# Gate columns and row of maxima of the last two tiles of a Hymba layer: spread by TensorE in two PSUM banks, before carried through DRAM

## What was changed

For tiles 14 and 15 (`SPREAD`) the store to DRAM and the two loads are gone. TensorE transposes the columns and multiplies the row of maxima with a broadcast of the identity's columns, as for tiles 0 to 3, but into the two banks of the mixer: both are put into `M_SEQ` between the numerators (`n23`) and the state products (`c01`, `c23`) of the tile before. VectorE copies the columns out (`late_columns`), ScalarE makes `Dt` and `RB` straight from the bank. Its `decays` of these tiles moves to the front: in pass 13 from behind the eviction of `v` to ahead of that of `q`, in pass 14 from behind `mixt` to ahead of `cb`.

```diff
--- before.py
+++ after.py
@@ -26,6 +26,7 @@
 M_SEQ = [('cl', SAMP), ('rb', SAMP), ('ds', SAMP), ('c01', SAMP), ('c23', SAMP), ('qk', SAMP), ('n1', SAMP),
          ('den', SAMP)]
 EARLY = 4
+SPREAD = (14, 15)
 T0_SEQ = [('xn', SAMP), ('xn', 0), ('xn', 1), ('xn', 2)]
 T1_SEQ = [('kT', SAMP)]
 C0_SLOTS = range(3, 11)
@@ -39,7 +40,8 @@
     A_SEQ += ([('out0', SAMP), ('out1', SAMP), ('pool', _t)] if _s else []) + ([('k', _n), ('v', _n)] if _in else [])
     A_SEQ += [('c0', _t - 3)] if _t in C0_SLOTS else []
     A_SEQ += ([('o', _n)] if _in else []) + [('out0', _t), ('out1', _t)]
-    M_SEQ += [(_w, _t) for _w in ('qk', 'n01', 'n23', 'c01', 'c23')] + ([('nv', SAMP), ('nt', SAMP)] if _t == S_SLOT - 1 else [])
+    M_SEQ += [(_w, _t) for _w in ('qk', 'n01', 'n23')] + ([('cl', _t + 1), ('rb', _t + 1)] if _t + 1 in SPREAD else []) + \
+             [(_w, _t) for _w in ('c01', 'c23')] + ([('nv', SAMP), ('nt', SAMP)] if _t == S_SLOT - 1 else [])
     T0_SEQ += [('xn', _n), ('x2', _t - 1)] if _t in LATE_TR else []
     T0_SEQ += [('xn', _t + 3)] if _t + 1 not in LATE_TR and _t + 3 < NT else []
     T0_SEQ += [('x2', SAMP)] if _s else []
@@ -447,6 +449,9 @@
                 if t == SAMP:
                     free_m('cl', t)
                     filled_m(columns_by_pe(m_bank('cl', t), rowsS, 80), 'cl', t)
+                elif t in SPREAD:
+                    free_m('cl', t)
+                    filled_m(columns_by_pe(m_bank('cl', t), rowsP, 128), 'cl', t)
                 else:
                     if t >= 1:
                         te.wait_ge(S('cl_drained'), t)
@@ -457,6 +462,9 @@
                 if t == SAMP:
                     free_m('rb', t)
                     filled_m(spread_by_pe(m_bank('rb', t), rowsS, 64), 'rb', t)
+                elif t in SPREAD:
+                    free_m('rb', t)
+                    filled_m(spread_by_pe(m_bank('rb', t), rowsP, 128), 'rb', t)
                 else:
                     if t >= 1:
                         te.wait_ge(S('rb_drained'), t)
@@ -601,7 +609,7 @@
                         gates(n)
                     fill(t, 'g')
                     numerators(t)
-                    if t + 1 < EARLY:
+                    if t + 1 < EARLY or t + 1 in SPREAD:
                         row_columns(t + 1)
                         row_spread(t + 1)
                 if n < NT:
@@ -820,6 +828,10 @@
                 if t < EARLY:
                     se.wait_ge(S('rb_filled'), t + 1)
                     se.wait_ge(S('cl_drained'), t + 1)
+                elif t in SPREAD:
+                    m_filled('rb', t)
+                    n = NM[('cl', t)]
+                    se.wait_ge(S('m%d_drained' % (n % 2)), n // 2 + 1)
                 else:
                     se.wait_ge(S('rb'), 16 * (t - EARLY + 1))
                     se.wait_ge(S('cl%d' % (t % 3)), 16 * ((t - EARLY) // 3 + 1))
@@ -837,6 +849,15 @@
                     for h in range(4):
                         ins = A(Dt[:, h, :], PU[1][:, h * 128:(h + 1) * 128], AF.Exp, scale=-1.0, bias=c[:, h:h + 1])
                     ins.then_inc(S('rb_drained'), 1)
+                    A(dec[t % 2][:], RB[:, :, 127], AF.Copy)._wait_ge(S('act'), seen).then_inc(S('inter'), 1)
+                elif t in SPREAD:
+                    se.wait_ge(S('qs_ready'), t)
+                    bank = m_bank('rb', t)
+                    own(A(RB[:], h4(bank[:]), AF.Exp, scale=-1.0))
+                    seen = own.n
+                    for h in range(4):
+                        ins = A(Dt[:, h, :], bank[:, h * 128:(h + 1) * 128], AF.Exp, scale=-1.0, bias=c[:, h:h + 1])
+                    m_drained(ins, 'rb', t)
                     A(dec[t % 2][:], RB[:, :, 127], AF.Copy)._wait_ge(S('act'), seen).then_inc(S('inter'), 1)
                 else:
                     for h in range(4):
@@ -965,12 +986,10 @@
                     cb(t + 1)
                 if n < NT:
                     v_evict(n)
-                if EARLY <= t + 1 < NT - 1:
+                if EARLY <= t + 1 < NT and t + 1 not in SPREAD:
                     decays(t + 1)
                 fill(t, 'k')
                 mixt(t)
-                if t + 1 == NT - 1:
-                    decays(t + 1)
                 if t == S_SLOT - 1:
                     m_filled('nt', SAMP)
                     c = NA[('c0', 7)]
@@ -1161,8 +1180,10 @@
                 gate(stt(rows[:, LF_, :], g_[32:36, 0, :], 0.0, g_[32:36, 1, :], ALU.min, ALU.subtract), 'LF', t)
                 gate(after_gate(ve.tensor_tensor_scan(out=fm[:, 0, :], data0=rows[:, LF_, :], data1=zeros4, initial=Fc,
                                                       op0=ALU.add, op1=ALU.add)), 'FF', t)
-                if t > EARLY:
+                if EARLY < t < SPREAD[0] + 1:
                     ve.wait_ge(S('rows_out'), 16 * (t - EARLY))
+                if t - 1 in SPREAD:
+                    m_filled('rb', t - 1)
                 gate(after_gate(tt(rows[:, AA_, :], g_[0:4, 0, :], fm[:, 0, :], ALU.subtract)), 'AA', t)
                 gate(after_gate(ve.tensor_tensor_scan(out=fm[:, 1, :], data0=rows[:, AA_, :], data1=rows[:, AA_, :], initial=Mc,
                                                       op0=ALU.max, op1=ALU.max)), 'MM', t)
@@ -1193,11 +1214,18 @@
                 ve.wait_ge(S('t1_filled'), N1[('kT', t)] + 1)
                 if t < EARLY:
                     ve.wait_ge(S('cl_drained'), t + 1)
+                elif t in SPREAD:
+                    m_drained_wait('cl', t)
                 else:
                     ve.wait_ge(S('cl%d' % (t % 3)), 16 * ((t - EARLY) // 3 + 1))
                 if t >= 1:
                     m_filled('c23', t - 1)
                 tt(kw[:], h4(T1[:, 0:512]), colL[t % 3][:, 8:12].unsqueeze(2).to_broadcast([128, 4, 128]), ALU.mult).then_inc(S('t1_drained'), 1)
+
+            def late_columns(t):
+                m_filled('cl', t)
+                ve.wait_ge(S('inter'), t - 2)
+                m_drained(ve.tensor_copy(out=colL[t % 3][:], in_=m_bank('cl', t)[:, 0:12]), 'cl', t)
 
             def columns(t):
                 ve.wait_ge(S('cl_filled'), t + 1)
@@ -1380,6 +1408,8 @@
                 den(t)
                 if t + 1 < EARLY:
                     columns(t + 1)
+                if t + 1 in SPREAD:
+                    late_columns(t + 1)
                 if t in LATE_TR:
                     xn2t(t - 1)
                 if n < NT:
@@ -1542,6 +1572,9 @@
             def mask(t):
                 if t < EARLY:
                     ge.wait_ge(S('rb_drained'), t + 1)
+                elif t in SPREAD:
+                    n = NM[('rb', t)]
+                    ge.wait_ge(S('m%d_drained' % (n % 2)), n // 2 + 1)
                 else:
                     ge.wait_ge(S('dt_exp'), t - EARLY + 1)
                 keep(Dt[:], [[0, 4], [1, 128]], ALU.is_ge, 0, -1).then_inc(S('dt_ready'), 1)
@@ -1748,7 +1781,7 @@
                 if t == 14:
                     x2_free(13)
                     x2_load(3)
-                if EARLY <= t + 1 < NT:
+                if EARLY <= t + 1 < SPREAD[0]:
                     rb_in(t + 1)
                 if t == S_SLOT + 1:
                     x2_store(SAMP)
@@ -1756,12 +1789,12 @@
                 if t == 15:
                     x2_free(16)
                     x2_load(2)
-                if EARLY <= t + 2 < NT:
+                if EARLY <= t + 2 < SPREAD[0]:
                     rows_out(t + 2)
                 while groups_for(stored) <= M_FIRST[(t, 'u')] + FILL[t]['u']:
                     a_store(stored)
                     stored += 1
-                if EARLY <= t + 2 < NT:
+                if EARLY <= t + 2 < SPREAD[0]:
                     cols_in(t + 2)
                 while groups_for(stored) <= M_FIRST[(t, 'k')] + FILL[t]['k']:
                     a_store(stored)
@@ -1799,7 +1832,7 @@
 
             n = NA[('out1', NT - 1)]
             sy.wait_ge(S('a%d_filled' % (n % 2)), n // 2 + 1)
-            sy.wait_ge(S('rows_out'), 16 * (NT - EARLY))
+            sy.wait_ge(S('rows_out'), 16 * (SPREAD[0] - EARLY))
             sy.wait_ge(S('m_p'), 16)
             a_load(2)
             while stored < 60:
```

## What the kernel has to compute

```python
def mlstm_chunk(carry, inp):
    C0, n0, m0 = carry
    q, k, v, ig, lf = inp
    b = jnp.cumsum(lf, axis=-1)
    dmat = jnp.where(mask, b[..., :, None] - b[..., None, :] + ig[..., None, :], -jnp.inf)
    m = jnp.maximum(b + m0[..., None], jnp.max(dmat, axis=-1))
    inter = jnp.exp(b + m0[..., None] - m)
    qk = jnp.einsum('bhtk,bhsk->bhts', q, k) * jnp.exp(dmat - m[..., None])
    num = inter[..., None] * jnp.einsum('bhtk,bhkv->bhtv', q, C0) + jnp.einsum('bhts,bhsv->bhtv', qk, v)
    den = inter * jnp.einsum('bhtk,bhk->bht', q, n0) + jnp.sum(qk, axis=-1)
    h = num / jnp.maximum(jnp.abs(den), jnp.exp(-m))[..., None]
    ws = jnp.exp(b[..., -1:] - b + ig - m[..., -1:])
    C1 = decay0[..., None, None] * C0 + jnp.einsum('bhs,bhsk,bhsv->bhkv', ws, k, v)
...
def block(x, ...):
    u, q, k, v, o, ig, lf = mixer_inputs(x, norm1, w_in, b_gate)
    ...                                   # pooling mixer beside the mLSTM
    x = x + mixer_output(pool_out, h, o, head_gain, w_out, x.dtype)
    a = jnp.square(jax.nn.relu(jnp.einsum('btd,df->btf', rmsnorm(x, norm2), w_up)))
    return x + jnp.einsum('btf,fd->btd', a, w_down), ...
```

## Baseline

| | |
|---|---|
| time, median of 3 runs | 819.17 us (818.77 to 822.78) |
| the profiled execution, its slowest core | span 823.4 us |
| the eight cores | 810.9 to 823.4 us, granted TensorE clock 0.983 to 0.995 |
| TensorE products busy | 756.7 us, 92% of the span |
| VectorE, ScalarE, GpSimd busy | 49%, 44%, 21% |
| 455 to 482 us (pass 13) | TensorE 24.61 of 27 us, transfer engines 0.22, 50 GB/s, clock 1.00 |
| 482 to 508 us (pass 14) | TensorE 25.23 of 26 us, transfer engines 1.02, 141 GB/s, clock 1.00 |
| 508 to 530 us (pass 15) | TensorE 13.51 of 22 us, transfer engines 1.03, 176 GB/s, clock 0.84 |
| 530 to 552 us | TensorE 19.26 of 22 us, transfer engines 0.69, 118 GB/s, clock 0.93 |

### Profiler output for the unedited kernel

One profiled execution on the slowest core, in us unless ns is written; L12 is line 12 of the kernel. 1 busy time (PEld: TensorE's weight loads), 2 busy tenths in 40 slices (PEclk: granted clock), 3 DMA queues, 4 the chain that ended last, 5 costly groups with the idle time before them and its releaser, 6 DMA issues.

```text
span 823.4 us, 19376 instructions; the slowest of 8 cores (810.9 to 823.4 us)
## 1 busy us (share of the span) xinstructions
PE 756.7 (92%) x6859; PEld 525.9 (64%) x6859; DVE 403.7 (49%) x902; ACT 358.5 (44%) x885; POOL 175.8 (21%) x228
## 2 busy tenths in 40 slices
PE   2887879999999999999999999689999999989997
PEld 2674667787787787786787677578544444464443
DVE  1667565575685675674666663533222424222212
ACT  4266555756656656656657464233101101001102
POOL 4057242123124124023023042112101101000000
PEclk9999899999999999999999999799999999999999
DMA  9998997242242242241232269979353765553511
GB/s 161 166 194 172 161 170 144 76 109 65 71 125 66 66 129 66 67 125 57 66 105 67 40 119 156 174 119 186 113 175 130 224 236 194 203 206 115 186 45 51
DMA packets 65693, 104.99 MB, mean 128 GB/s; under 512 B 23216, under 2 KB 38512, under 8 KB 63808
## 3 DMA queue, kind: packets, MB, share of 16 engines
q1 hardware_dynamic: 51344, 77.06, 30.6%
q0 software_dynamic: 13824, 26.35, 22.8%
q10 hardware_dynamic: 432, 0.35, 0.1%
HBM read 93.38 MB, written 36.70 MB: 158 GB/s over the span
## 4 chain that ended last, share of the span: by engine, by line
PE 81%; DMA 6%; issue 5%; DVE 5%; ACT 3%; DVEq 0%; ACTq 0%; POOL 0%; SPq 0%; POOLq 0%
PE B L698 27%; PE B L374 24%; PE B L347 9%; PE B L500 7%; PE B L358 7%; DMA aTd<-ast 4%; DMA wk<-w_in 2%; PE B L328 1%; PE B L381 1%; PE B L671 1%; PE B L336 1%; ACT Dt L712 1%; PE B L663 1%; PE B L414 1%; ACT rr L712 0%
## 5 line engine op out<-in xcount | busy, mean ns | idle before, releaser
L374 PE MATMUL B<-xn2T,wup 128*128 128x256 bf16 x2048 | 241.6, 275 | 9.5 <-ACT rr L712 6.6
L374 PEld LDWEIGHTS B<-xn2T,wup 128*128 128x128 bf16 x2048 | 198.0, 99 | 40.1 <-issue 13.0
L698 PE MATMUL B<-wdn,aTl 128*128 128x512 bf16 x1024 | 222.7, 379 | 0.0
L698 PEld LDWEIGHTS B<-wdn,aTl 128*128 128x128 bf16 x1024 | 99.6, 98 | 119.2
L1044 DVE TENSOR_TENSOR ast<-rr 128x512 bf16<-128x512 f32 x116 | 97.2, 844 | 126.0 <-ACT rr L712 112.8
L712 ACT ACTIVATE rr<-B 128x512 f32<-128x512 f32 x132 | 78.1, 595 | 123.8 <-PE B L374 108.7
L1044 DVE TENSOR_TENSOR xt<-xt,B 128x512 f32<-128x512 f32 (+1 forms) x68 | 46.5, 686 | 172.2 <-PE B L698 139.0
L712 ACT ACTIVATE junk<-xt 128x1024 bf16<-128x1024 f32 (+2 forms) x18 | 18.2, 1009 | 210.6 <-DVE xt L1044 210.6
L500 PE MATMUL B<-w_out_sb,mixT 128*128 128x512 bf16 (+1 forms) x272 | 61.6, 379 | 5.7 <-issue 2.6
L1500 POOL TENSOR_SCALAR_AFFINE_SELECT Dt<-Dt 128x512 f32<-128x512 f32 x16 | 10.6, 660 | 229.2 <-ACT Dt L712 209.6
L500 PEld LDWEIGHTS B<-w_out_sb,mixT 128*128 128x128 bf16 (+1 forms) x272 | 25.6, 98 | 40.3 <-issue 12.5
(11 more groups left out here) (232 smaller groups left out, 933.2 us busy)
## 6 DMA issues: line engine op xcount, KB each, us to landing
aTd<-ast SPq DMA_DIRECT2D x56, 256.0 KB, 2.8
aTl<-aTd SPq DMA_DIRECT2D x14, 1024.0 KB, 6.5
xt<-xp SPq DMA_DIRECT2D x16, 512.0 KB, 5.5
wup<-w_up POOLq DMA_DIRECT2D x8, 1024.0 KB, 22.0
wdn<-w_down POOLq DMA_DIRECT2D x32, 256.0 KB, 7.9
yp<-xt SPq DMA_DIRECT2D x15, 512.0 KB, 5.4
x2d<-xt SPq DMA_DIRECT2D x14, 512.0 KB, 2.9
xt<-x2d SPq DMA_DIRECT2D x14, 512.0 KB, 8.3
```

What stands on the lines that cost most here:

```text
L374: ins = te.matmul(b[:, hf * 256:(hf + 1) * 256], lhsT=wup[f // 4][:, k, (f % 4) * 128:(f % 4 + 1) * 128], rhs=xn2T[g % 2][:, k, :], start= ...
L698: ins = te.matmul(b[0:rows_, :], lhsT=av[:, f, 0:rows_], rhs=wdn[f // 4][:, f % 4, half * 512:(half + 1) * 512], start=f == 0, stop=f == 31)
```

## Expected

TensorE was taken to set the pace until stores and loads fill the transfer engines. Plus 3 us for the first slip, less 1.8 us of broadcast, the second slip vanishing, gave about plus 1.3 us: 820.5 us, range 816 to 826.

## Timing with the edit

New time over old: 1.0094, so slower.

The changed kernel takes 828.9 us in the median, where the kernel before takes 819.2 us beside it. The ratio is 1.0094, 95% interval 1.0067 to 1.0122, which is 7.7 us. It is slower. Its profiled execution has spans of 816.8 to 826.6 us over the eight cores.

A forecast was written before the change was run, and what follows sets the result against it.

The forecast's parts named there:

- the slip of pass 13: Tile 14's bank waits: second half of the state product 5 us late, about 2 given back by later waits, plus 3 us.
- three later waits: TensorE waits of 0.93, 0.55 and 0.74 us behind the state product of pass 13, claimed to give about 2 us back.
- the strongest way to slower: New stops, close together, let TensorE's clock fall and both slips stay: 825.5 us; slower had a chance of 0.28.
- both slips: Delays from bank waits around the state products: plus 3 us for tile 14, plus 3.5 us for tile 15.
- The waits: TensorE waits for banks ScalarE empties: about 1.7 us for tile 14, 1 us for tile 15; second state product waits too.
- What the change removes: About 256 KB of broadcast, some 1.8 us of transfers, and 2.1 us of exponentials before a 0.74 us wait; nothing waits long.
- the crowded stretch of the transfers: Where activation stores and down-weight loads fill the transfer engines, share 1.02 and 1.03 behind 482 us; broadcast removal saves 1.8 us.
- The second slip: Tile 15's delay, plus 3.5 us, claimed to vanish in later TensorE waits of 4.94 and 3.46 us, as transfers set the end.

## Review

### Why the prediction was wrong

The forecast was no change that counts: 820.5 us, 816 to 826, with most of the weight within 0.5%. Measured were 828.9 us beside 819.2 us, a ratio of 1.0094 (1.0067 to 1.0122).

**The main cause.** The row of maxima of the next tile now lies in one of the two banks of the mixer, between the numerators and the state products. TensorE cannot begin the second state product until ScalarE has made its exponentials out of that bank, which it does behind a relu, the gate rows and the head factors. So TensorE stands still for 1.52 and 3.21 us in pass 13 and 0.72 and 2.29 us in pass 14, on all eight cores, and behind these stops its clock falls to the lower of its two levels (1.2 for 2.4 GHz), on six cores in pass 13 and on five in pass 14: 32 products take 3.59 us instead of 1.96. With the bank copied out at once and the exponentials back at their old places, so that the waits of 3.21 and 2.29 us vanish while the spread and its own waits stay, the ratio was 1.0013 (0.9993 to 1.0034). With the waits filled with unread products, so that the work slips as much and only idleness and slow clock vanish, it was 1.0008 (0.9982 to 1.0034). With nothing of the change but one such wait, and the early exponentials that it waits for, put into the kernel before, it was 1.0104 (1.0055 to 1.0154), and with that wait filled 1.0028 (1.0001 to 1.0055).

The slip alone hardly costs: with the waits filled, all 5.4 us that pass 13 takes longer at full clock were still there, and the ratio was 1.0008. The slow clock behind the short waits alone hardly costs either: with the bank copied out early it still fell on six cores in pass 13 and on five in pass 14, though less time was lost to it (2.6 us in the mean of both passes together, not 4.1), and the ratio was 1.0013. The loss comes where the long waits and the slow clock behind them add up. Why the rest of the program takes up the one and not both is not shown.

**The step that failed: the slip of pass 13.** It was put at 3 us: the second half of the state product 5 us late, less 2 us that three later waits give back. On a core whose clock held, that product began 10.5 us behind the last numerator, where the state products had begun 4.2 us behind it: 6.4 us late. Three things were left out or mis-sized. The spread's own products, those that make the columns and the row, take 0.31 and 1.12 us. They and the wait ahead of them push the input product behind them, with it ScalarE's eviction of `u`, the relu, the head factors and so the very exponentials that TensorE then waits for: the head factors ended 8.7 us behind the last numerator, not 7.0, though the forecast reckoned from where they stood in the kernel before. And the later waits gave back about 1.4 us, not 2: those of 0.93 and 0.74 us went, but the one ahead of the key product grew from 0.55 to 0.78 us. At full clock 5.4 us are left at the key product (17.8 for 12.4 us from the first numerator) and 4.6 us at the start of pass 14.

**The clock: named, but as the unlikely case, and at nothing in the sum.** The falling clock was put down as the strongest way to slower, at 825.5 us, with both slips staying. It was the common case: in pass 13 it fell on six of eight cores, in the profiled execution and in that of a repeat of the same kernel, and added 1.5 to 5.8 us to the 5.4, 2.6 us in the mean of all eight. In pass 14 it added up to 3.3 us, 1.5 in the mean; no core escaped it in both passes. The time of the program is that of its slowest core, and in both profiled executions one core took 23.6 us for pass 13 instead of 17.8. But the loss is not the slowest core's alone: in the repeat the mean span of all eight cores was 822.8 us, beside 815.5 us of the kernel before. The Trainium skill, "TensorE: Matmul & The Clock Gate", "What's actually happening", says that the gate sets the clock by how busy TensorE has been recently, and lists two states; the cores that took 1.96 and 3.59 us for the same products in one execution agree. The same page, "Why this matters for your kernels", warns of idle gaps between bursts of products, as throughput drops behind them; the run with the gaps filled, 1.0008 for 1.0094, agrees. The gaps it warns of are longer than the stops of 1.52 and 0.72 us behind which the clock fell here, and the measurement decides. Why the clock held on two cores in pass 13 with the same stops is not shown.

**The waits: right in kind and place.** About 1.7 us were expected ahead of the columns of tile 14, 1.52 came; a second state product held up by ScalarE's exponentials was expected, and came in both passes, 3.21 and 2.29 us. In pass 14 the slip was put at 3.5 us; on three cores whose clock held it is 4.2 us (30.4 for 26.2), the spread's products being left out there too.

**What the change removes: right that nothing waited for it, and a gain that is not shown.** Moved bytes fell from 104.99 to 104.44 MB. The forecast took 1.8 us off for that; no run shows this term, and the crowded stretch of the transfers stayed, with a share of 1.00 from 500 to 516 us on the slowest core. As was forecast, it began later: from 480 to 500 us the share on core 5 was 0.47, where the kernel before had 0.93. Two slips of its arithmetic change nothing: 3 less 1.8 is 1.2 us, not 1.3, and 460.9 us with 2.1 us of exponentials is 463.0 us, not 463.2.

**The second slip, taken up by later waits: right in the mean, but read from one core.** Pass 14 grew by 4.6 us in the mean, and from the first numerator of pass 15 to the down product 5.3 us came back (57.8 to 52.5 us). But the profile read for it was that of the slowest core, and its waits of 4.94 and 3.46 us in pass 15 are on few others: five of the eight took 26.2 or 26.3 us for pass 14 to 15 in the same execution, it 31.3. What those five gave back stood later and was smaller, such as 3.24 us on core 4, where VectorE had waited 3.42 us for a store. The two stretches together took 83.0 us on the five, and 84.3 in the mean of the changed kernel, so about 1.3 us stayed there. With tile 15 alone spread by TensorE, 3.1 of the 4.8 us of pass 14 came back, and the ratio was 1.0023 (1.0004 to 1.0043). In sum, by means over the cores, the four stretches grew by 8.0, less 0.8, plus 4.6, less 5.3: 6.5 us, beside 1.3 us in the forecast.

**What stays open.** The idle wait alone cost more than its pass shows: of the 5.3 us between it and the filled one, 3.0 stand in later stretches. That is one profiled execution of each, but the mean spans over four and ten executions say much the same: 5.4 us over the kernel before with the idle wait, 0.9 with the filled one. Whether the slow clock moves the stores against the loads of the weights was not settled.

### What to carry to other kernels

Before a product is put into a bank that is shared in a fixed order, ask who empties it and what stands ahead of that in the emptying engine's queue; if it is more than a copy, copy it out at once and compute from the copy (1.0013 instead of 1.0094 here). When such a wait is priced, move the emptying engine's work along with what the change itself delays. Reckon a new stop of TensorE twice, as time and as the slow clock behind it, and on every core; a stop that cannot be removed can be filled with unread products (1.0028 instead of 1.0104). And before a slip is said to be taken up by a later wait, see in the other cores' timelines whether they have that wait.

### What the runs showed of the hardware

- The clock of TensorE fell behind stops as short as 1.52 us (in pass 13) and 0.72 us (in pass 14, with the bank copied out early), each followed by 1.4 us of small f32 products, in a stretch otherwise busy. It fell on some cores only, with the same program and equal stops: behind 1.52 and 3.21 us, pass 13 of the changed kernel took 17.8 us on two cores and 19.3 to 23.6 us on six; behind 0.72 us, 48 products took 7.07 us on five cores and 5.40 on three. Behind the waits of 0.93, 0.55 and 0.74 us in pass 13 of the kernel before it stayed at 1.00 on all eight.
- With the two waits of each pass filled (in pass 13, 14 unread products of 512 columns between two state products take 3.18 us) the clock stayed at 1.00 on every core, and all eight cores took the same 17.8 us for pass 13, to within 0.1 us. On the way to the down product they differ by up to 5 us.
- One stop of 4.04 us in pass 13, with the exponentials that it waits for moved forward, cost 1.04% (0.55 to 1.54), 8.6 us of 823.9, about twice its own length; filled with unread products, 0.28% (0.01 to 0.55).
